# Two table rows gathered early into buffers used twice, and GpSimd's row products cut in four

## The edit

Two rows are gathered ahead of the rest. The index of a group is finished in the slot that makes the second half of the selection, not in the next one, and the query tiles have one more slot of such work, ahead of the evacuation of the third tile. Rows 0 and 1 go into the two buffers that held scale rows, VectorE multiplies them behind the third query tile's evacuation, and rows 4 and 5 take the same two buffers again; the order of the other buffers in the ring is shifted by this. Ahead of the last tile's evacuation VectorE multiplies rows 2, 4 and 5 instead of 0, 1 and 2. GpSimd's product of a row is cut into four pieces of 512 columns, one behind each of four gathers, the first behind the seventh gather after the row's own, where the whole product stood behind the eighth.

```diff
--- before.py
+++ after.py
@@ -68,11 +68,11 @@
 TOPK = 16
 SLOTS = PH * TOPK
 GATH = 14
-ROW_AT = (14, 15, 4, 8, 5, 9, 6, 10, 7, 11, 0, 1, 2, 3)
-ROW_CHUNK = (0, 0, 1, 1, 2, 2, 3, 3, 4, 4, 4, 4, 4, 4)
-FIRST_ROWS = 3
+ROW_AT = (4, 8, 14, 15, 5, 9, 6, 10, 7, 11, 0, 1, 2, 3)
+ROW_CHUNK = (1, 1, 0, 0, 2, 2, 3, 3, 4, 4, 4, 4, 4, 4)
+LEAD_ROWS, FIRST_ROWS = 2, 6
 SHARE = 4
-POOL_SHARE, POOL_UNTIL, POOL_BEHIND = 6, 118, 8
+POOL_SHARE, POOL_UNTIL, POOL_BEHIND, POOL_PIECES = 6, 118, 7, 4
 GELU_AT, GATES_AT = 96, 60
 LAST_ROWS = 12
 GROUPS = 4
@@ -415,12 +415,23 @@
         rows_g = view("rows_g", "UH", 0, [max(ROW_AT) + 1, D])
         assert region["UH"] + 14 * D == region["P"] + 4096
 
+        def place(q):
+
+            return q + LEAD_ROWS if q < LEAD_ROWS else (q - LEAD_ROWS) % GATH
+
+        def user_before(q):
+
+            if q < 2 * LEAD_ROWS:
+                return None
+            return q - 2 * LEAD_ROWS if q < 3 * LEAD_ROWS else q - GATH if q >= GATH + LEAD_ROWS else None
+
         def row(q):
-            return rows_g[:, ROW_AT[q % GATH], :]
+            return rows_g[:, ROW_AT[place(q)], :]
 
         def row_landed(q):
 
-            return sem(f"row_landed{q % GATH}"), 16 * (q // GATH + 1)
+            times = 1 + sum(place(p) == place(q) for p in range(q))
+            return sem(f"row_landed{place(q)}"), 16 * times
 
         def row_free(q):
 
@@ -606,10 +617,14 @@
             for r, made in enumerate((sc_row, sh_row)):
                 pool.dma_start(made[:, :], mod_rows[2 + r, :].partition_broadcast(P)).then_inc(sem("rows_loaded"), 16)
 
-            def multiply(q):
-                pool.wait_ge(*row_landed(q))
-                pool.wait_ge(sem("xn2_ready"), 1)
-                pool.tensor_tensor(row(q), row(q), XN2[:, 0, :], ALU.mult).then_inc(sem("pool_made"), 1)
+            def multiply(q, piece):
+                w = slice(piece * CW, (piece + 1) * CW)
+                if piece == 0:
+                    pool.wait_ge(*row_landed(q))
+                    pool.wait_ge(sem("xn2_ready"), 1)
+                ins = pool.tensor_tensor(row(q)[:, w], row(q)[:, w], XN2[:, 0, w], ALU.mult)
+                if piece == POOL_PIECES - 1:
+                    ins.then_inc(sem("pool_made"), 1)
 
             for p, (table, b) in enumerate((("u_tab", 0), ("v_tab", 0), ("u_tab", 1), ("v_tab", 1))):
                 for s in range(SLOTS):
@@ -617,19 +632,21 @@
                     if table == "u_tab" and s % GSTEP == 0:
                         pool.wait_ge(sem("idx_ready"), b * GROUPS + s // GSTEP + 1)
                         pool.sem_inc(sem("gathers"), 1)
-                    if q < GATH:
-                        if not ROW_CHUNK[q]:
-                            pool.wait_ge(sem("xn2_ready"), NB)
-                        pool.wait_ge(split_used, NCH - SLOTS_W + ROW_CHUNK[q])
+                    if user_before(q) is not None:
+                        pool.wait_ge(*row_free(user_before(q)))
+                    elif ROW_CHUNK[place(q)]:
+                        pool.wait_ge(split_used, NCH - SLOTS_W + ROW_CHUNK[place(q)])
                     else:
-                        pool.wait_ge(*row_free(q - GATH))
+                        pool.wait_ge(sem("xn2_ready"), NB)
                     pool.sem_inc(sem("gathers"), 1)
                     pool.indirect_dma_start(
                         out=row(q), out_offset=None, in_=a[table],
                         in_offset=bass.IndirectOffsetOnAxis(ap=idx[:, b, s:s + 1], axis=0),
                     ).then_inc(row_landed(q)[0], 16)
-                    if q >= POOL_BEHIND and by_pool(q - POOL_BEHIND):
-                        multiply(q - POOL_BEHIND)
+                    for piece in range(POOL_PIECES):
+                        made = q - POOL_BEHIND - piece
+                        if made >= 0 and by_pool(made):
+                            multiply(made, piece)
             pool.wait_ge(sem("sum_kept"), 1)
             pool.tensor_tensor(gated_v[:, 1, :], gated_v[:, 1, :], gb2[:, :], ALU.mult).then_inc(sem("pool_made"), 1)
             pool.wait_ge(sem("pool_made"), POOL_MADE + 1)
@@ -1826,6 +1843,8 @@
                     lo(n + LEAD + m, i, per)
                     if not work_first:
                         next(work, None)
+                if work_first and n + CPT < NCH:
+                    next(work, None)
                 if n + CPT < NCH:
                     dve.wait_ge(split_used, lin(n + CPT, i, per))
                 evacuate()
@@ -2604,11 +2623,15 @@
                     dve.wait_ge(sem("pq_turned"), 2 * (t - 1))
                 if t == OUT_TILES - 1:
                     next(begun, None)
-                    for q in range(FIRST_ROWS):
-                        dot(0, q, XN2[:, 0, :])
+                    for q in range(LEAD_ROWS, FIRST_ROWS):
+                        if not by_pool(q):
+                            dot(0, q, XN2[:, 0, :])
                     next(begun, None)
                     dve.wait_ge(split_used, NCH)
                 dve.tensor_copy(q_tok[:, t % 2, 1, :], ACC[par][1][:, :]).then_inc(acc_free_dve, 1)
+                if t == OUT_TILES - 2:
+                    for q in range(LEAD_ROWS):
+                        dot(0, q, XN2[:, 0, :])
 
             def landed(q):
                 dve.wait_ge(*row_landed(q))
@@ -2654,12 +2677,14 @@
                     link(dve.tensor_tensor(hot[:, :, :, :], hot[:, :, :, :], of[:, :, s, :].unsqueeze(2).to_broadcast(full),
                                            ALU.mult))
                     link(dve.tensor_reduce(exp_f[s][:, :], hots, AX.X, ALU.add))
-                    yield
+                    if s == 0:
+                        yield
                 link(dve.scalar_tensor_tensor(pick_f[:, :], exp_f[0][:, :], float(NKEY), exp_f[1][:, :], ALU.mult, ALU.add))
                 mine = slice(GSTEP * g, GSTEP * (g + 1))
                 w = gate_w[:, b, mine].rearrange("p (h k) -> p h k", k=TOPK)
                 link(dve.tensor_tensor(w, best_v[:, :, :], best_v[:, :, 0:1].to_broadcast([P, GH, TOPK]), ALU.subtract))
                 dve.tensor_copy(idx[:, b, mine], pick_f[:, :]).then_inc(sem("idx_ready"), 1)
+                yield
 
             def choices(which):
                 for b, g in which:
@@ -2688,7 +2713,7 @@
 
             begun = early()
             linear_among(S_WQ, Q_WQ, 0, 2, to_q, islice(begun, 2 * CPT))
-            linear_among(S_WQ, Q_WQ, 2, OUT_TILES, to_q, islice(begun, 2 * CPT), work_first=True)
+            linear_among(S_WQ, Q_WQ, 2, OUT_TILES, to_q, islice(begun, 2 * CPT + 1), work_first=True)
 
             def weights(b):
```

## What the kernel has to compute

```python
def peer_ffn(h, wq, keys, u_tab, v_tab):
    q = (ht @ wq).reshape(n, PEER_HEADS, 2, PEER_DK // 2)
    s = jnp.einsum('nhpc,pkc->nhpk', q, keys)
    s1, i1 = lax.top_k(s[:, :, 0], PEER_TOPK)
    s2, i2 = lax.top_k(s[:, :, 1], PEER_TOPK)
    sc, ci = lax.top_k(all pairwise sums of s1 and s2, PEER_TOPK)
    e = i1[ci // PEER_TOPK] * N_KEYS + i2[ci % PEER_TOPK]
    gate = jax.nn.softmax(sc, axis=-1)
    # for each block of 128 tokens
    a = jnp.einsum('nd,nhkd->nhk', xb, u_tab[eb])
    w = gb * jax.nn.gelu(a)
    out = jnp.einsum('nhk,nhkd->nd', w, v_tab[eb])
```

## Where the time went without the edit

| | |
|---|---|
| time, median of 3 (lowest to highest) | 3034.07 us (3032.74 to 3034.8) |
| profiled execution: time, span | 3034.68 us, 3032.9 us |
| TensorE / VectorE busy share of the span | 69% / 81% |
| ScalarE / GpSimd busy share | 29% / 22% |
| chain that ended last: TensorE, transfers, VectorE | 57%, 24%, 13% |
| of that chain, gathers of v_tab / of u_tab | 18% / 5% |
| DMA, mean over the span | 316 GB/s |
| gathers, median from issue to landing: u_tab / v_tab | 23.1 us / 30.5 us |

### Its profile

How to read it: one execution, slowest core, us unless ns; L and a number is a source line. 1 busy time by engine, 2 the same in 40 slices (tenths; PEclk the granted TensorE clock), 3 DMA queues, 4 the chain that set the end, 5 groups by cost and what they waited for, 6 DMA issues and landing times.

```text
span 3032.9 us, 24673 instructions
## 1 busy us (share of the span) xinstructions
PE 2102.1 (69%) x8538; PEld 1577.9 (52%) x8538; DVE 2464.2 (81%) x2634; ACT 888.0 (29%) x931; POOL 653.5 (22%) x656
## 2 busy tenths in 40 slices
PE   9999999999999999999999900004555200016552
PEld 7888888888888888788788800001222000002221
DVE  6675689999999987576566899979997899987677
ACT  5544443333334465535455311110000000000001
POOL 0000000000000000000000166773333343333332
PEclk9999999999999999999999955556777555557876
DMA  6454778888888964444354699999999999999997
GB/s 243 172 206 167 292 264 326 325 338 336 333 340 331 346 245 167 145 154 163 125 210 170 224 418 396 418 422 421 422 422 421 422 422 422 422 422 422 422 421 309
DMA packets 133192, 958.53 MB, mean 316 GB/s; under 512 B 14833, under 2 KB 15153, under 8 KB 17137
## 3 DMA queue, kind: packets, MB, share of 16 engines
q0 software_dynamic: 89824, 650.98, 52.7%
q1 hardware_dynamic: 43136, 305.91, 27.4%
q10 hardware_dynamic: 146, 0.53, 0.0%
HBM read 955.23 MB, written 2.13 MB: 316 GB/s over the span
## 4 chain that ended last, share of the span: by engine, by line
PE 57%; DMA 24%; DVE 13%; issue 3%; POOL 2%; ACT 1%; SPq 0%; POOLq 0%; DVEq 0%; ACTq 0%
DMA rows_g<-in_v_tab_dram,idx 18%; PE bank L653 17%; PE bank L657 17%; PE bank L654 17%; DVE rows_g L2686 9%; DMA rows_g<-in_u_tab_dram,idx 5%; PE bank L1195 3%; POOL rows_g L627 2%; PE bank L687 1%; DVE bank L2735 1%; PE bank L1010 0%; PE bank L955 0%; DMA raw<-in_wstream_dram 0%; PE bank L695 0%; DVE WL L1819 0%
## 5 line engine op out<-in xcount | busy, mean ns | idle before, releaser
L1819 DVE TENSOR_TENSOR WL<-raw,WH 128x2048 fp32r<-128x2048 f32 x287 | 657.2, 2291 | 294.4 <-ACT WH L1209 288.9
L1195 PE MATMUL bank<-rows_g,diag 128*128 128x512 f32 x488 | 354.3, 893 | 733.1 <-DMA rows_g<-in_v_tab_dram,idx 733.1
L653 PE MATMUL bank<-WH,UH 128*128 128x512 f32 x1952 | 771.0, 395 | 3.3 <-DVE WL L1819 2.9
L657 PE MATMUL bank<-WH,UL 128*128 128x512 f32 x1952 | 761.2, 390 | 0.0
L654 PE MATMUL bank<-WL,UH 128*128 128x512 f32 x1952 | 760.9, 390 | 0.0
L1209 ACT ACTIVATE WH<-raw 128x2048 fp32r<-128x2048 f32 x287 | 550.2, 1918 | 676.2 <-DMA raw<-in_wstream_dram 659.9
L1195 PEld LDWEIGHTS bank<-rows_g,diag 128*128 128x128 f32 x488 | 135.5, 291 | 952.6 <-issue 653.5
L2686 DVE CUSTOM_DVE_ANT_0 rows_g<-rows_g,bank 128x2048 f32<-128x2048 f32 x233 | 524.5, 2286 | 36.0 <-DMA rows_g<-in_u_tab_dram,idx 35.4
L2735 DVE SCALAR_TENSOR_TENSOR bank<-rows_g,gate_w,bank 128x2048 f32<-128x2048 f32 x193 | 454.6, 2355 | 116.1 <-DMA rows_g<-in_v_tab_dram,idx 98.3
L653 PEld LDWEIGHTS bank<-WH,UH 128*128 128x128 f32 x1952 | 367.2, 188 | 79.9 <-issue 2.8
L657 PEld LDWEIGHTS bank<-WH,UL 128*128 128x128 f32 x1952 | 367.1, 188 | 77.4
(11 more groups left out here) (414 smaller groups left out, 1608.7 us busy)
## 6 DMA issues: line engine op xcount, KB each, us to landing
raw<-in_wstream_dram SPq DMA_DIRECT2D x288, 1024.0 KB, 4.9
ada_w<-in_ada_dram POOLq DMA_DIRECT2D x96, 1024.0 KB, 7.2
rows_g<-in_u_tab_dram,idx POOLq DMA_INDIRECT x256, 23.1
rows_g<-in_v_tab_dram,idx POOLq DMA_INDIRECT x256, 30.5
X<-in_x_dram SPq DMA_DIRECT2D x4, 512.0 KB, 9.5
c_row<-in_c_rows_dram POOLq DMA_DIRECT2D x1, 2048.0 KB, 8.7
ctx_x<-in_ctx_dram POOLq DMA_DIRECT2D x1, 2048.0 KB, 10.5
gb<-mod_rows POOLq DMA_DIRECT2D x2, 1024.0 KB, 5.8
```

The costliest lines, as they stand in the source:

```text
L653: pe.matmul(o, ah[:, k0 + k, t], wh[:, w], start=first and k == 0, stop=False)
L657: mm = pe.matmul(o, al[:, k0 + k, t], wh[:, w], start=False, stop=last and k == nk - 1)
L1195: mm = pe.matmul(bank[c], diag[:, n % 2, :], row(q)[:, c * CW:(c + 1) * CW], start=s == mine[0], stop=s == mine[-1])
L1819: dve.tensor_tensor(WL[:, n % SLOTS_W, :], raw[:, n % SLOTS_W, :], WH[:, n % SLOTS_W, :].bitcast(F32), ALU.subtract).then_inc(lo_ready, 1)
```

## A guess before measuring

The prediction took transfer of rows through one ring to bound the kernel from the first gather on. From 3034.1 us it took 5.0 (early start) and 4.9 (stalls), added 2 (idle transfer): 3026 us, range 3018 to 3034.

## Timing with the edit

The kernel needs nearly the same time, 0.15% less.

The changed kernel took 3029.74 us (3026.72 to 3033.32), the kernel before 3034.04 us (3030.39 to 3038.41); the ratio is 0.9985, 95% interval 0.9979 to 0.9991. That is 4.3 us less (2.7 to 6.4 by the interval).

A forecast was written before the change was run, and what follows sets the result against it.

The forecast's parts named there:

- What bounds the kernel: From the first gather on, transfer through one ring of 14 buffers: 512 rows, each 2.48 us at 422 GB/s.
- The stalls of VectorE: Between 1850 and 1900 us, shorter GpSimd pieces free buffers sooner and restore 381 GB/s to 422, regaining 4.9 us.
- The early start: First gather 7.3 us sooner, near 1714.9 us; ring two rows ahead when the query stage ends, at most 5.0 us.
- the term for what is given back: Around the last query tile's late evacuation, ScalarE's first sum and row 17's buffer: about 2 us of idle transfer.
- The waits for rows 0 and 1: In the query stage, VectorE waits for both rows to land; counted within the about 2 us of idle transfer.
- The way to the other side that was feared: Waits on rows 0 and 1 delay weight-chunk splitting, late evacuation starves the ring: 5 us each, 3039 us; slower 0.08.

## Looking back

### Why the forecast direction was right and the gain half of the forecast

The forecast was 3026 us, 8 us less; the kernel took 3029.74 us, 4.3 us less. The main cause: the 4.3 us come from the transfers no longer falling behind in the later part of the first table, for the first block of tokens. Between 96 and 166 us behind ScalarE's evacuation of the last query tile the rows came at 389 GB/s before and at 422 GB/s after, 5.5 us of transfer regained (70 us times 1 - 389/422). GpSimd's pieces bring that about by themselves: with the pieces alone the kernel took 3030.59 us, ratio 0.9987 (0.9978 to 0.9996), beside 0.9985 (0.9979 to 0.9991) for the whole change. The early rows added nothing measurable: alone, with GpSimd's products whole, they took 3034.21 us, ratio 0.9999 (0.9990 to 1.0008).

**What bounds the kernel.** The forecast counted in rows of 2.48 us at 422 GB/s. That held: 422 GB/s is the rate of every steady stretch, before and after. Transfer time lost, a stretch's length times (1 - rate/422), fell from 17.7 to 12.2 us over the stretches that lost any, and the time fell by 4.3 us.

**The stalls of VectorE, 4.9 us forecast.** The forecast: pieces shorten VectorE's stalls beside GpSimd's products, buffers come free sooner, and that later part runs at the full rate again. Right in mechanism and near in size. Before, five operations of 32 or 64 columns on VectorE lasted 3.2 to 4.5 us because they stood behind GpSimd's whole product of 4.53 us; VectorE freed buffers late, and GpSimd's gathers waited for it. The product that the cast of 3.25 us, from 1842.13 us, met in the kernel before:

```profile
1840.82 4.51 POOL L612 TENSOR_TENSOR rows_g<-rows_g,XN 128x2048 f32<-128x2048 f32 x1
```

The waits of GpSimd's engine for VectorE between 1840 and 1910 us, before, with the pieces alone, and after the whole change:

```profile
POOL rows_g L627 <- DVE dots L2686: 15.7, 8, 3.8
```

```profile
POOL rows_g L631 <- DVE dots L2692: 11.3, 9, 3.0
```

```profile
POOL rows_g L642 <- DVE dots L2711: 5.3, 3, 4.3
```

(us in all, times, longest.) In these 70 us VectorE multiplied 25 rows before, 27 with the pieces alone and 29 after. By the Trainium skill, SBUF — State Buffer, Who interferes with whom, VectorE in its two-port modes, which a cast can enter, and GpSimd share a pair of ports that one instruction holds to its end while the other blocks. The trace agrees where a cast that takes 0.19 us alone took 3.25 us beside GpSimd's product. One part of the reasoning was too narrow: that the pieces are short is not enough. Four pieces one straight after the other kept VectorE's short operations out to the end of the fourth (a cast of 3.65 us beside four pieces of 4.92 us together), and with that cut the kernel before took 3036.4 us, ratio 1.0007. With a gather of some 1 us between two pieces the same cast took 1.20 us. The gathers between the pieces do a second thing: the next gather no longer waits for a whole product. That hold-up by itself does not make transfers fall behind, as the stretch from 96 to 166 us ran at 422 GB/s with whole products, early rows and no products ahead of the last evacuation (3028.57 us). What shorter stalls and earlier gathers give each, where a kernel had both troubles, was not separated.

**The early start, 5.0 us forecast, less 2 us.** The forecast: two rows gathered 7 us sooner put the ring two rows ahead, and about 2 us of that are lost where row 17 waits for its buffer. Here it failed, in the term for what is given back. The first gather was forecast at 1714.9 us and went out at 1715.13, and the lead was made: 2.7 us of transfer from 34 to 19 us ahead of the last evacuation, and 2.6 us around it, together 5.3 us. But 5.3 us was given back, not 2. First, 3.2 us between 19 and 4 us ahead of the evacuation (the rate fell from 383 to 293 GB/s): rows 0 and 1 had landed, row 2 still waited for its weight chunk until 1726.67 us, and three of the next gathers took 2.7 to 3.0 us to issue instead of 0.94, beside VectorE operations with two inputs in SBUF, among them the product of row 1 that the change put there. The forecast had no price for this. Row 2 itself, the next to go out, was no earlier than before. Second, 2.1 us between 11 and 56 us behind it: three products ahead of the last evacuation delayed it, ScalarE's copy of the tokens began 12.8 us behind its own evacuation (1757.68 - 1744.92) where it was 4.0 us before (1748.40 - 1744.41), its first sum came after that, and row 17 waited 3.0 us for the buffer. This wait had been forecast, at about 2 us for all. The copy of the tokens, before and after:

```profile
1748.40 1.88 ACT L1728 ACTIVATE bank<-XN 128x2048 f32<-128x2048 f32 x1 [3.39 <-DVE q_tok L2611]
```

```profile
1757.68 1.88 ACT L1745 ACTIVATE bank<-XN 128x2048 f32<-128x2048 f32 x1 [12.16 <-DVE q_tok L2631]
```

The forecast put the delay down to three more products, but the kernel before also multiplied three rows there. Its products began at 1738.32 us, while TensorE still worked on the tile, and were done at 1745.0 us, as ScalarE evacuated it. In the change two products, the waits for rows 0 and 1 and a slice of selection come first, so the three begin at 1746.07 us, when ScalarE has already evacuated its half:

```profile
1738.32 2.29 DVE L2686 CUSTOM_DVE_ANT_0 rows_g<-rows_g,XN 128x2048 f32<-128x2048 f32 x1
```

```profile
1746.07 2.28 DVE L2711 CUSTOM_DVE_ANT_0 rows_g<-rows_g,XN 128x2048 f32<-128x2048 f32 x1
```

That the second part was a cost of the held evacuation, and not of the lead, is shown by taking the three products from ahead of it. The change then took 3028.36 us, ratio 0.9979 (0.9969 to 0.9988), and the early rows with whole products 3028.57 us, ratio 0.9979 (0.9970 to 0.9988), where they had 0.9999 with the products ahead. So in that form the early rows pay, and VectorE is far enough ahead that the pieces add nothing measurable. Whether moving the products would pay as well in the kernel before, without the early rows, was not run.

**The waits for rows 0 and 1.** The way to the other side that was feared, a late splitting of the last weight chunks, did not come about: VectorE waited 1.64 and 1.46 us, and ScalarE evacuated its half of the last query tile 0.5 us later than before (1744.92 and 1744.41 us), a difference already there ahead of the first gather. VectorE's half, behind the three products, came 9.3 us later (1756.87 and 1747.59 us); that is the cost counted above.

What stays open: in single profiles the losses depend on which operations happen to meet. With the early rows alone VectorE's busy time fell by 9 us although the products were whole, and by 15 us with the three products moved as well; each is one profile. The share of the first give-back that is due to the slow issues, against the wait for the chunk, was not tested by a run of its own. The profiles suggest that over half is row 2's slow issue: in the kernel with the three products moved, which does the same up to there, row 2 was issued in 0.94 us and that stretch lost 2.3 us, while the four other kernels with early rows issued it in 2.51 to 3.01 us and lost 4.4 to 5.0.

### What to carry to other kernels

When a ring of transfers bounds a stage, write down for each stretch how much of the steady rate is lost, before and after, counted from a common event: a lead that is made and given back then shows as two numbers, where the total shows nothing. Ask of every early transfer what the next one waits for, and of every piece of work put ahead of an evacuation whose buffer it delays. If a long GpSimd operation stalls VectorE's short ones, put something else of GpSimd's between its pieces; here cutting it was not enough.

### What was not expected of the hardware

- Four GpSimd operations back to back shut short VectorE operations out like one: a cast of 0.19 us took 3.65 us beside four pieces of 4.92 us together, and a 32-column operation 4.91 us. A VectorE product of 2048 columns with both inputs in SBUF did get in between two such pieces: it took 3.34 us beside them, and 6.57 us beside a whole product.
- The issue of an indirect gather on GpSimd, 0.94 us, became 2.73 to 3.01 us when it began during a VectorE operation of 2048 columns with both inputs in SBUF, and ended 0.8 us after it (1731.23 + 2.75 against 1730.88 + 2.29). Beside products that read the tokens from PSUM it stayed at 0.94 to 0.97 us.
- A product of VectorE from SBUF that met GpSimd's product of a whole row took 6.57 us in place of 2.29, and GpSimd's 5.64 in place of 4.53.
